# Products of constants that nobody reads, placed in TensorE's waits and behind each unit's values in the mLSTM of a two-layer mixer kernel

## The edit

`keep_busy(b, n, rows)` issues n products of the identity (128 columns of weights, on `rows` rows) with 512 columns of a constant row pattern, into bank b. Each overwrites the one before, and nothing reads them. In each of the two layers there are three ahead of the scores of head 0, ten behind those, five behind the gates' transposes (all on 64 rows), and one on 128 rows behind the values of each of the eight units. A wait on `gate_cols` is added behind unit 0, as bank 0 holds the gates' transposes until then.

```diff
@@ -1897,6 +1897,13 @@
                     ins.then_inc(sm("m_T"), 1)
+                def keep_busy(b, n, rows):
+
+                    for _ in range(n):
+                        mm(bank[b][:, :], cst("ident", np_=rows), view(CS, C_AT["reset"][0], (1, 512), np_=rows), start=True,
+                           stop=True)
+
+                keep_busy(6, 3, 64)
                 pe.wait_ge(sm("mq_T"), 2 * (l + 1))
                 pe.wait_ge(sm("mk_T"), 2 * (l + 1))
                 pe.wait_ge(sm("v1"), 5 * (l + 1))
@@ -1937,6 +1944,7 @@
                 m_scores(0)
+                keep_busy(6, 10, 64)
                 pe.wait_ge(sm("gate_rows_ready"), l + 1)
                 m_stabiliser(0)
                 m_stabiliser(1)
@@ -1946,10 +1954,14 @@
                 ins.then_inc(sm("gates_T"), 1)
+                keep_busy(7, 5, 64)
                 for u in range(8):
                     if u + 2 < 8:
                         m_stabiliser(u + 2)
                     m_values(u)
+                    if u == 0:
+                        pe.wait_ge(sm("gate_cols"), l + 1)
+                    keep_busy(0, 1, P)
                     if u % 2 and u < 7:
                         m_scores(u // 2 + 1)
```

## What the kernel has to compute

```python
def mlstm_scan(state, q, k, v, ig, lf):
    tri = jnp.tril(jnp.ones((SCAN_CHUNK, SCAN_CHUNK), bool))
    def step(carry, inp):
        cmat, nvec, m = carry
        qc, kc, vc, ic, fc = inp
        b = jnp.cumsum(fc, axis=-1)
        log_d = jnp.where(tri, b[..., :, None] - b[..., None, :] + ic[..., None, :], -jnp.inf)
        log_inter = b + m[..., None]
        m_t = jnp.maximum(log_inter, jnp.max(log_d, axis=-1))
        d = jnp.exp(log_d - m_t[..., None])
        w_inter = jnp.exp(log_inter - m_t)
        s = jnp.einsum('bhtd,bhsd->bhts', qc, kc) * d
        num = jnp.einsum('bhts,bhsv->bhtv', s, vc) + w_inter[..., None] * jnp.einsum('bhtd,bhdv->bhtv', qc, cmat)
        den = jnp.sum(s, -1) + w_inter * jnp.einsum('bhtd,bhd->bht', qc, nvec)
        h = num / jnp.maximum(jnp.abs(den), jnp.exp(-m_t))[..., None]
...
```

## Baseline

| | |
|---|---|
| TensorE busy | 2293.3 us, 91% |
| VectorE busy | 1610.6 us, 64% |
| ScalarE busy | 1207.6 us, 48% |
| chain that ended last | PE 84%, DVE 8%, ACT 3%, DMA 2% |
| granted TensorE clock, mean of the span | 0.912 |
| mLSTM loop of layer 0 (211.43 to 280.28) | clock 0.50, TensorE busy 64.59 of 68.85 us |
| of it, 64-row scores alone (242.73 to 246.15) | clock 0.50, TensorE busy 3.42 of 3.42 us |
| mLSTM loop of layer 1 (1107.65 to 1157.51) | clock 0.50, TensorE busy 47.01 of 49.86 us |

### One profiled run, no edit

The page is one execution under the profiler, slowest core; times in us unless marked ns, Lnnn a source line. Parts: engine busy times, 40 slices in busy tenths (PEclk is TensorE's granted clock), DMA queues, the critical chain, the costliest instruction groups (busy, mean ns, idle before and its releaser), DMA issues.

```text
span 2517.5 us, 27717 instructions
## 1 busy us (share of the span) xinstructions
PE 2293.3 (91%) x10381; PEld 1777.3 (71%) x10382; DVE 1610.6 (64%) x1780; ACT 1207.6 (48%) x1265; POOL 5.4 (0%) x17
## 2 busy tenths in 40 slices
PE   4997888898999995979887999999999999999896
PEld 2994655556888875956546788788888888888784
DVE  1224446465444436234536989888888989898786
ACT  2224334142222214233414777777677777777674
POOL 0000000000000000000000000000000000000000
PEclk8995687799999997967877999999999999999998
DMA  7230164012233220312403999999999999999894
GB/s 271 72 109 0 58 230 148 1 67 74 78 100 100 93 80 29 118 34 100 168 17 136 349 367 354 362 353 367 356 359 365 357 363 355 365 357 344 301 370 158
DMA packets 241720, 521.44 MB, mean 207 GB/s; under 512 B 11284, under 2 KB 46952, under 8 KB 241512
## 3 DMA queue, kind: packets, MB, share of 16 engines
q1 hardware_dynamic: 237360, 512.14, 57.2%
q10 hardware_dynamic: 4280, 8.22, 1.0%
HBM read 519.27 MB, written 1.05 MB: 207 GB/s over the span
## 4 chain that ended last, share of the span: by engine, by line
PE 84%; DVE 8%; ACT 3%; DMA 2%; issue 1%; ACTq 1%; SPq 0%; DVEq 0%
PE bank L2268 9%; PE bank L2269 9%; PE bank L2270 9%; PE bank L309 6%; PE bank L312 6%; PE bank L313 6%; PE bank L2297 4%; PE bank L2298 4%; PE bank L2299 4%; PE bank L2092 3%; PE bank L1935 2%; PE bank L1804 2%; PE bank L2222 2%; PE bank L2226 2%; PE bank L2227 2%
## 5 line engine op out<-in xcount | busy, mean ns | idle before, releaser
L2269 PE MATMUL bank<-GW_hi_lo,SC_hi_lo 128*128 128x512 f32 x1008 | 398.1, 395 | 0.0
L1585 DVE TENSOR_TENSOR GW_hi_lo<-GW,HT_hi_lo 128x2048 fp32r<-128x2048 f32 x126 | 287.8, 2290 | 51.8 <-ACT HT_hi_lo L721 50.8
L721 ACT ACTIVATE HT_hi_lo<-GW 128x2048 fp32r<-128x2048 f32 x126 | 241.5, 1919 | 76.0 <-DMA GW<-in_moe_w_gu_dram 75.0
L313 PE MATMUL bank<-SC_hi_lo,HT_hi_lo 128*128 128x512 f32 (+4 forms) x736 | 273.5, 372 | 0.0
L2269 PEld LDWEIGHTS bank<-GW_hi_lo,SC_hi_lo 128*128 128x128 f32 x1008 | 189.9, 188 | 41.6
L2268 PE MATMUL bank<-HT_hi_lo,SC_hi_lo 128*128 128x512 f32 x504 | 200.6, 398 | 6.8 <-DVE SC_hi_lo L1611 5.0
L2270 PE MATMUL bank<-HT_hi_lo,SC_hi_lo 128*128 128x512 f32 x504 | 200.0, 397 | 0.0
L2298 PE MATMUL bank<-DW_hi_lo,SC_hi_lo 128*128 128x512 f32 x496 | 194.8, 393 | 0.0
L1585 DVE TENSOR_TENSOR GW_hi_lo<-GW,SC_hi_lo 128x2048 fp32r<-128x2048 f32 x63 | 144.3, 2290 | 26.3 <-ACT SC_hi_lo L721 26.2
L1591 DVE TENSOR_TENSOR DW_hi_lo<-DW,SC_hi_lo 128x2048 fp32r<-128x2048 f32 x62 | 142.0, 2291 | 21.6 <-ACT SC_hi_lo L731 21.4
L1591 DVE TENSOR_TENSOR DW_hi_lo<-DW,LNR_hi_lo 128x2048 fp32r<-128x2048 f32 x62 | 142.0, 2291 | 21.5 <-ACT LNR_hi_lo L731 20.4
(11 more groups left out here) (340 smaller groups left out, 4519.3 us busy)
## 6 DMA issues: line engine op xcount, KB each, us to landing
GW<-in_moe_w_gu_dram SPq DMA_DIRECT2D x252, 1024.0 KB, 5.2
DW<-in_moe_w_down_dram SPq DMA_DIRECT2D x124, 1024.0 KB, 4.9
GW<-in_w_ada_dram SPq DMA_DIRECT2D x96, 512.0 KB, 5.6
GW<-in_ffn_w_gu_dram SPq DMA_DIRECT2D x44, 512.0 KB, 4.9
GW<-in_w_in_dram SPq DMA_DIRECT2D x40, 436.0 KB, 4.2
DW<-in_ffn_w_down_dram SPq DMA_DIRECT2D x11, 1024.0 KB, 4.8
GW<-in_w_out_dram SPq DMA_DIRECT2D x8, 512.0 KB, 5.8
DW<-in_w_out_dram SPq DMA_DIRECT2D x8, 512.0 KB, 9.3
```

What stands on the lines that cost most here:

```text
L313: out.append(nc.tensor.matmul(dst, ll, rh, start=False, stop=kt == KT - 1))
L721: A(e_hi(w, 4 * h, 4 * WC), view(*e_raw(w, 4 * h, 4 * WC)), ACT.Copy).then_inc(sm(f"ehi_{w}"), 1)
L1585: V.tensor_tensor(rview(*at), view(*at), e_hi(w, 4 * h, 4 * WC).bitcast(F32), ALU.subtract).then_inc(sm(f"elo_{w}"), 1)
L2269: mm(dst, xh, e_lo(w, kt), start=False, stop=False)
```

## Timing with the edit

Change in run time: +1.1%.

The changed kernel took 2544.29 us (median of 4 runs, 2533.66 to 2552.52) beside 2514.68 us for the kernel before in the same comparison: a ratio of 1.0106 with a 95% interval of 1.0069 to 1.0144, so it is slower, by some 27 us or 1.1%. The profiled execution took 2533.66 us, its span is 2531.8 us.

The account below looks back on a forecast made before the run. TensorE at half clock was taken to bound the mLSTM stage. Loops -19 and -13 us and 2.5 us per entry summed to -37; 9 us given back for clock drops left -28: 2491 us, range 2458 to 2528.

Parts of the forecast that it names:

- The loops are bound by TensorE at half clock: mLSTM loops over units: TensorE sets the pace at clock 0.50, busy 64.59 of 68.85 us and 47.01 of 49.86.
- The products in the entry hold the clock and fit the waits, for 2.5 us in each layer: mLSTM entry: at full clock ten and five products just fit waits of 9.45 and 4.95 us; each layer gains 2.5 us.
- The clock holds in the loop, with drops that cost 9 us: Loops: clock at 1.00 gives -19 us in layer 0, -13 in layer 1; drops at times give back some 9 us.
- A lost clock comes back soon: Loops: implied by drops only "at times", giving back some 9 us in all.
- Where it drops inside the loop: Loops: the clock drops at times where TensorE waits for weighing behind the scores, part of the 9 us given back.
- The price of a pair of units at full clock: Layer 0 loop: stabilisers 2.0, values 4.5, scores 2.7, added products 2.0, DVE wait 1.2: 12.4 us for about 17.2.
- The whole sum of -37 us: Both layers at full clock: loops -19 and -13 us, entry gain 2.5 us each, before 9 us given back.
- The strongest way to slower: 64-row products don't hold the clock; overruns 9.5 and 4.5, eight products 15: 29 us a layer, about 2577 us; slower 0.12.
- both branches of the forecast: Entry and loops: either the clock holds, 2491 us (faster 0.70), or 64-row products lose it, about 2577 us (slower 0.12).

## Afterwards

### Why the prediction was wrong: the full clock was lost ahead of the loop, and one product a unit doesn't bring it back

The main cause of the measured outcome is the sixteen products behind the units' values, eight in each layer. They ran at half clock, with TensorE having little idle time there to hide them in, and held it for 1.81 us each; only the last of layer 1 ran at full clock, for 0.91 us. With these alone taken out and the eighteen per layer at the entry left in, the kernel took 1.0008 times the kernel before (0.9983 to 1.0034) where the change takes 1.0106. The loops over the units, counted from the first values to the end of the attention's transposes, went from 83.70 and 63.03 us to 69.46 and 52.21: 14.2 and 10.8 us, beside the 24 to 25 us between the medians or ratios of the two kernels.

Point by point:

- **The loops are bound by TensorE at half clock: right.** A kernel with the change's products, the five of them on 128 rows, and with the waits ahead of the loop and behind each head's scores filled too, kept the clock at 1.00 through both loops. They took 49.02 and 38.96 us in place of 70.10 and 51.37, with the added products in them, and the kernel took 0.9886 times the kernel before (0.9858 to 0.9914).
- **The products in the entry hold the clock and fit the waits, for 2.5 us in each layer: right in layer 0, wrong in layer 1.** In layer 0 the ten took 8.75 us in a wait of 9.45 us, the clock stayed at 1.00, and the entry shrank from 30.08 to 27.92 us, by 2.2 us. In layer 1 VectorE's scans end later than TensorE's ten products: TensorE waited for 1.18 us, and the clock fell at about 1107.3, just as the five began. Those took 8.44 us in place of 4.51, and the entry grew from 28.39 to 30.05 us.
- **The clock holds in the loop, with drops that cost 9 us: the step that failed.** The forecast took the full clock of the entry over into the loop. But in layer 0, between the fifth product and the first values, TensorE was busy for 1.12 of 3.28 us, since it waited 0.60 us for ScalarE's decays and 1.56 us for VectorE's weighing. Near the end of that, at about 206.2, the clock fell, and it stayed at 0.50 for 81.63 us. In layer 1 it had fallen before. The change fills the waits in which TensorE stood idle for long and leaves these. With the 1.56 us filled and the five products on 128 rows in place of 64, the clock lasted into the loop; which of the two did it in layer 0 isn't shown.
- **A lost clock comes back soon: wrong, and this made the size.** Only 9 us given back for all drops has the clock return soon after each, and the forecast names nothing that would lift it. The 1.81 us product behind each unit, among 65-column values and 64-row products, didn't lift it in layer 0 until about 288. With products of keys in place of the constants the loops were as slow (80.11 and 62.94 us, ratio 1.0085), so it isn't what the operands hold. With two products behind each unit the mean clock was 0.75 and 0.86 in the two loops, and the ratio 0.9991. In layer 0 it came back once in each pair of units and was lost again behind each head's scores.
- **Where it drops inside the loop: right, but the change never got so far.** The forecast named the wait for weighing behind the scores. With the entry filled the clock lasted through two units in layer 0 and fell with the 1.94 us of that wait. With those waits filled too it never fell in either loop. What was wrong is the price: the forecast had small dips that mend themselves, and after the first one the clock was at 0.50 until near the loop's end.
- **The price of a pair of units at full clock: right in total.** The forecast had 12.4 us, 11.2 of work and 1.2 of waiting for VectorE. With the entry filled the first pair of layer 0 ran at full clock, with one product behind each unit as in the change, and took 12.42 us (208.79 to 221.21): 10.48 busy and 1.94 waiting, so two errors of 0.7 us cancel. The pair at half clock that it was set against, 17.2 us, is the loop divided by four; the pair with its scores took 18.45 us (211.43 to 229.88 in the kernel before). The whole sum of -37 us was for a clock that holds, and in the kernel that held it the stages were 34.7 us shorter than before. The change doesn't create that condition.
- **The strongest way to slower** had the eight products a layer cost 15 us, close to what they did (the loops are 13.6 and 11.7 us longer). But it was tied to the 64-row products losing the clock at the entry, which didn't happen in layer 0. So both branches of the forecast put entry and loop together, while in layer 0 the measured kernel has the entry of one and the loop of the other.

In layer 0 of the kernel with two products behind each unit the waits in the loop are 1.19 to 2.05 us long, and the clock goes up and down with each pair of units: it is back at about 226.3, 240.0, 257.0 and 274.1, and falls between these at 233.1, 250.2 and 267.3. In the loop of layer 0 in the change, with one product a unit, the clock stayed at 0.50 for 81.63 us while TensorE was recorded busy for 76.99 of them, so a busy TensorE in the profile is no sign by itself that the clock is up.

### What to carry to other kernels

In these runs filler work for TensorE paid where it carried a full clock over a wait, and cost where it stood on the busy path at half clock. The same kind of product gave a ratio of 0.9949 at the entry alone, with the five on 128 rows and two more ahead of the first values. It gave 1.0021 with one product behind each unit added to that, and 0.9886 with the loop's waits behind the scores filled too. The change, with 0.60, 1.56 and 1.9 us of waiting left uncovered, gave 1.0106. Price filler both ways before placing it: in an idle wait it was free here (8.75 us in 9.45), on the busy path it cost 0.91 us at full clock (in the kernel with the loop's waits filled) or 1.81 at half (in the change), each time. And read the granted clock from the last idle stretch ahead of a loop on, not from the stage before it.

### What the runs showed of the hardware that was not expected

- Holding and lifting differ. The 65-column values with 64-row products between them kept a full clock for 12.6 us (210.13 to 222.76, no filler in the loop, waits of 0.48 and 1.94 us in it). The same work at half clock didn't lift it in 68.85 us of the kernel before, nor with one product on 128 rows a unit in 81.63 us. With one product a unit it came back in the last pair of units at the earliest, where no stabilisers or scores stand between (at about 282.2 in layer 0 with the products of keys).
- Thirteen products on 64 rows with the scores, also on 64 rows, between them kept the clock at 1.00 for 14 us without a pause (182.50 to 196.51). But once it had fallen in layer 1, five products on 64 rows took 8.44 us and left it at 0.50, where five on 128 rows took 6.26 us and had it back.
- The clock fell with or behind short waits, of 1.18, 1.56 and 1.94 us. Their length alone doesn't decide it: in layer 1 of the kernel with two products behind each unit the clock stayed at 1.00 over a wait of 1.41 us and fell behind one of 0.65 us (at about 1144.5).
